# Odd attention: two score pairs moved into V's projection, bias transfers on SyncE; scatter weights moved to the last expert item

**Trace summary.** The page is one execution under the profiler, slowest core; times in us unless marked ns, Lnnn a source line. Parts: engine busy times, 40 slices in busy tenths (PEclk is TensorE's granted clock), DMA queues, the critical chain, the costliest instruction groups (busy, mean ns, idle before and its releaser), DMA issues.

```text
span 1946.6 us, 25802 instructions
## 1 busy us (share of the span) xinstructions
PE 1841.3 (95%) x9288; PEld 1467.2 (75%) x9288; DVE 1342.5 (69%) x1131; ACT 1098.5 (56%) x1037; POOL 83.6 (4%) x113
## 2 busy tenths in 40 slices
PE   4999988999999999977889999999999999999997
PEld 2856567788778888746768888888888888888885
DVE  3466536544654563264578888888888888888896
ACT  3234534434443352244467777777777777777774
POOL 2010003100000000021100000000000000000100
PEclk8999999999999999989899999999999999999999
DMA  9355877956455543331489999999999999999994
GB/s 351 137 220 217 316 202 237 342 186 193 153 191 178 193 152 128 99 76 29 156 308 378 371 384 361 395 375 374 383 365 387 373 376 382 363 391 363 379 394 154
DMA packets 261794, 535.83 MB, mean 275 GB/s; under 512 B 34177, under 2 KB 79409, under 8 KB 261729
## 3 DMA queue, kind: packets, MB, share of 16 engines
q1 hardware_dynamic: 236144, 502.85, 72.2%
q0 software_dynamic: 8176, 27.91, 4.2%
q10 hardware_dynamic: 17408, 4.20, 1.1%
HBM read 511.82 MB, written 23.07 MB: 275 GB/s over the span
## 4 chain that ended last, share of the span: by engine, by line
PE 88%; DVE 5%; ACT 3%; issue 2%; DMA 1%; ACTq 0%; SPq 0%; DVEq 0%
PE ps L1397 26%; PE ps L1399 25%; PE ps L1398 25%; PE ps L1589 2%; PE ps L1608 2%; PE ps L1415 2%; PE ps L1568 1%; PE ps L1835 1%; DVE wlo L924 1%; ACT whi L640 1%; DMA raw<-in_e_w_mod 1%; DVE neg_max L1061 1%; PE ps L1623 1%; DVE f_mod L977 1%; PE ps L1573 1%
## 5 line engine op out<-in xcount | busy, mean ns | idle before, releaser
L924 DVE TENSOR_TENSOR wlo<-raw,whi 128x2048 fp32r<-128x2048 f32 x428 | 979.0, 2292 | 319.1 <-ACT whi L640 318.7
L640 ACT ACTIVATE whi<-raw 128x2048 fp32r<-128x2048 f32 x428 | 819.4, 1918 | 387.4 <-PE ps L1399 377.2
L1397 PE MATMUL ps<-whi,hh 128*128 128x512 f32 x1504 | 597.6, 397 | 20.6 <-DVE wlo L924 6.1
L1399 PE MATMUL ps<-wlo,hh 128*128 128x512 f32 x1504 | 589.5, 392 | 0.0
L1398 PE MATMUL ps<-whi,hl 128*128 128x512 f32 x1504 | 589.1, 392 | 0.0
L1397 PEld LDWEIGHTS ps<-whi,hh 128*128 128x128 f32 x1504 | 285.0, 189 | 79.5 <-issue 14.2
L1399 PEld LDWEIGHTS ps<-wlo,hh 128*128 128x128 f32 x1504 | 284.7, 189 | 60.7
L1398 PEld LDWEIGHTS ps<-whi,hl 128*128 128x128 f32 x1504 | 285.4, 190 | 57.1
L1397 PE MATMUL ps<-whi,m_hth 128*128 128x512 f32 x448 | 178.1, 398 | 1.9 <-DVE m_htl L1333 1.9
L1399 PE MATMUL ps<-wlo,m_hth 128*128 128x512 f32 x448 | 178.1, 398 | 0.0
L1398 PE MATMUL ps<-whi,m_htl 128*128 128x512 f32 x448 | 178.0, 397 | 0.0
(11 more groups left out here) (236 smaller groups left out, 1492.0 us busy)
## 6 DMA issues: line engine op xcount, KB each, us to landing
raw<-in_o_w_gate SPq DMA_DIRECT2D x224, 512.0 KB, 5.4
raw<-in_o_w_up SPq DMA_DIRECT2D x224, 512.0 KB, 5.9
raw<-in_o_w_down SPq DMA_DIRECT2D x224, 512.0 KB, 5.3
raw<-in_e_w_mod SPq DMA_DIRECT2D x48, 512.0 KB, 9.0
raw<-in_o_w_mod SPq DMA_DIRECT2D x48, 512.0 KB, 6.2
raw<-in_e_w_gate SPq DMA_DIRECT2D x44, 512.0 KB, 4.0
raw<-in_e_w_up SPq DMA_DIRECT2D x44, 512.0 KB, 5.0
raw<-in_e_w_down SPq DMA_DIRECT2D x44, 512.0 KB, 4.3
```

Source lines behind the costliest of these rows:

```text
L640: act.activation(whi[:, n % SPLIT, :], raw[:, s % RAW, :], ACT.Copy).then_inc(hi_ready, 1)
L924: dve.tensor_tensor(wlo[:, n % SPLIT, :], raw[:, s % RAW, :], whi[:, n % SPLIT, :].bitcast(F32), ALU.subtract).then_inc(lo_ready, 1)
L1397: pe.matmul(out, lh, rh, start=start, stop=False)
L1399: return pe.matmul(out, lh, rl, start=False, stop=stop)
```

**Timings so far.**

| | before |
|---|---|
| median of 3 runs | 1949.58 us (1945.59 to 1951.35) |
| the profiled execution's own time | 1948.32 us |
| its span | 1946.6 us |
| TensorE (matmul) busy | 1841.3 us, 95% |
| VectorE busy | 1342.5 us, 69% |
| ScalarE busy | 1098.5 us, 56% |
| GpSimd busy | 83.6 us, 4% |
| chain that ended last | TensorE 88%, VectorE 5%, ScalarE 3% |

**Computes.**

```python
# odd mixer, latent queries; 16 heads of 64, 4 rows of 64 columns
q, k, v = split(h @ w_in, 3)
s_loc = where(col_in, q_row @ k_band + bias, NEG_INF)      # 256 local keys
s_ctx = q_row @ k_ctx                                      # 256 context keys
p = softmax(concat([s_loc, s_ctx]))
y = (p[..., :n_loc] @ v_band + p[..., n_loc:] @ v_ctx) @ w_out

# experts
top_val, top_idx = top_k(h @ w_router, 2)
gates = softmax(top_val) spread over the 8 experts
for e in range(8):
    out += gates[e] * ((silu(h @ w_gate[e]) * (h @ w_up[e])) @ w_down[e])
```

**Patch.** The last chunk of the odd projection uses banks 7, 4, 5, 6, so that banks 0 to 3 are free for the scores of the first two pairs, which TensorE makes between the two slots of that chunk. VectorE's maxima and ScalarE's exponentials of these pairs stand ahead of the drain of the chunk, and the attention starts its scores at the third pair. The bias transfers are issued by SyncE and not by ScalarE: the first four behind the fills of the output projection's weights, the others two by two, each two behind the maxima of the pair that used the buffers, and all of them between the first and the second two weight slots of the experts. `put` and `put_t` are made in the last item.

```diff
-ODD_BANKS = [..., (3, 4, 5, 6), (0, 1, 2, 7)]
+ODD_BANKS = [..., (3, 4, 5, 6), (7, 4, 5, 6)]

 # ScalarE, attention (exps() holds the waits and the two Exp of a pair, as before)
-                if at < pairs:
-                    ...
-                    ins.then_inc(s["p"], 1)
-                    if not plan["even"] and at + 2 < pairs:
-                        load_bias(2 * at + 4)
-                        load_bias(2 * at + 5)
+                if first <= at < pairs:
+                    exps(act, s, plan, p, at)
 # ScalarE, odd projection
             for n in range(6):
                 split_to(WIN1_S + 2 * n + 3)
+                if n == 5:
+                    for at in range(2):
+                        exps(act, attns[1], odd_plan, o_p, at)
...
-                if n == 3:
-                    act.wait_ge(bias["wrote"], 16)
-                    act.wait_ge(norms[3]["lo"], TILES)
-                    for u in range(4):
-                        load_bias(u)

 # SyncE
             fill_all(WOUT1_S, a["o_w_out"], 2)
...
+            def load_bias(u):
+                t, h = u // HEADS_O, u % HEADS_O
+                for r2 in range(2):
+                    row = 2 * t + r2
+                    src = bass.AP(bias_dram.tensor, ...)
+                    sp.dma_start(o_bias[r2 * GRID_W:(r2 + 1) * GRID_W, u % 4, :]..., src).then_inc(bias_landed[u % 4], 16)
-            gate_up_slots(MOE_S, 0, 0, 0)
+            sp.wait_ge(bias["wrote"], 16)
+            sp.wait_ge(norms[3]["lo"], TILES)
+            for u in range(4):
+                load_bias(u)
+            gate_up_slots(MOE_S, 0, 0, 0, (0, 1))
+            for u in range(4, 2 * HEADS_O):
+                if u % 2 == 0:
+                    sp.wait_ge(attns[1]["nm"], u // 2 - 1)
+                load_bias(u)
+            gate_up_slots(MOE_S, 0, 0, 0, (2, 3))

 # VectorE, odd projection (maxima() holds the bias add and the maximum of a pair, as before)
             for n in range(6):
                 split_to(WIN1_S + 2 * n + 3)
+                if n == 5:
+                    for at in range(2):
+                        maxima(attns[1], odd_plan, at)
...
-            attention(attns[1], odd_plan, o_p, o_pt)
+            attention(attns[1], odd_plan, o_p, o_pt, 2)

 # TensorE, odd projection
                 for half in range(2):
+                    if n == 5 and half == 1:
+                        for at in range(2):
+                            scores(attns[1], odd_plan, at)
                     s = WIN1_S + 2 * n + half
                     use(s)
                     for b in range(4):
+                        if n == 5 and half == 0 and b < 2:
+                            pe.wait_ge(gemms[1]["act"], 8 + 2 * b)
+                            pe.wait_ge(gemms[1]["dve"], 8 + 2 * b)

 # experts, VectorE: the four tensor_scalar and the add that make put
-            (ahead of value_load of the number of items)
+            def last_places(): ...
                 for c in range(1, CHUNKS_O):
                     step(i * CHUNKS_O + c - 1)
+                    if combines and c == 1:
+                        last_places()
 # experts, TensorE
             turn_chunk(0)
-            pe.wait_ge(router["picked"], 3)
-            for t in range(2):
-                ins = pe.transpose(ps[:, 6, t * P:(t + 1) * P], put[:, t, :], ident)
-            ins.then_inc(router["turned"], 1)
-            pe.wait_ge(router["copied"], 2)
...
+                    elif c == 3:      # last item only: the same wait and transposes
...
             down(MOE_S + 4, end, end, False, True, halves=True)
+            pe.wait_ge(router["copied"], 2)
 # experts, ScalarE: the copy to put_t
-            (ahead of value_load)
+                    if places and c == 3: ...   # last item only
```

More of the change, by code:

```diff
@@ L54 @@
 TURN_BANKS = (2, 3, 6, 0, 1, 5, 4, 2, 3, 6)
-ODD_BANKS = [(0, 1, 2, 7), (0, 1, 2, 7), (3, 4, 5, 6), (0, 1, 2, 7), (3, 4, 5, 6), (0, 1, 2, 7)]
+ODD_BANKS = [(0, 1, 2, 7), (0, 1, 2, 7), (3, 4, 5, 6), (0, 1, 2, 7), (3, 4, 5, 6), (7, 4, 5, 6)]
 WIN0_S = KD
@@ L381, in o_part, with exps, attention_act @@
             return o_sb[:, (g % 2) * N:(g % 2 + 1) * N]
-        def attention_act(act, s, plan, p, pt, mod_copy, split_to, load_bias, gate):
+        def exps(act, s, plan, p, at):
+            g, n = at // 4, nkeys(plan, at // 4)
+            act.wait_ge(s["nm"], at + 1)
+            if at >= 2:
+                act.wait_ge(s["t"], at - 1)
+            for i in range(2):
+                h = 2 * (at % 4) + i
+                ins = act.activation(buf(p, at % 2, i)[:, 0:n], ps[:, 2 * (at % 2) + i, 0:n], ACT.Exp,
+                                     bias=neg_max[:, g % 2, h:h + 1], accum_out=exp_sum[:, g % 2, h:h + 1])
+            if has_sink(plan, g):
+                h = 2 * (at % 4)
+                ins = act.activation(sink_exp[:, g % 2, h:h + 2], sink_arg[:, g % 2, h:h + 2], ACT.Exp)
+            ins.then_inc(s["p"], 1)
+        def attention_act(act, s, plan, p, pt, mod_copy, split_to, gate, first=0):
             pairs = 4 * plan["groups"]
@@ L510, in _, with gate_up_slots @@
             od = a["o_w_down"].rearrange("o e (b p) n -> p (o e b) n", p=P)
[L512 to L518, removed]
+            def gate_up_slots(s, turns, e, c, part=(0, 1, 2, 3)):
+                for x in part:
+                    w, half = (og, ou)[x // 2], x % 2
+                    dst = raw[:, (s + x) % RAW, :].rearrange("p (k n) -> p k n", n=N)
+                    k0 = e * KD + 4 * half
+                    fill(s + x, [(dst[:, k:k + 2], w[:, bass.ds(k0 + k, 2), c * N:(c + 1) * N]) for k in (0, 2)], turns)
             def down_slots(s, turns, e, c):
@@ L534, in next_item_slots @@
                 down_slots(MOE_S + 8, turn0 + CHUNKS_O - 1, e, CHUNKS_O - 1)
-            gate_up_slots(MOE_S, 0, 0, 0)
+            def load_bias(u):
+                t, h = u // HEADS_O, u % HEADS_O
+                for r2 in range(2):
+                    row = 2 * t + r2
+                    src = bass.AP(bias_dram.tensor, (h * ROW_SHIFTS + ROWS - 1 - row) * GRID_W * P + GRID_W - 1,
+                                  [[P - 1, GRID_W], [GRID_W * P, ROWS], [1, GRID_W]])
+                    sp.dma_start(o_bias[r2 * GRID_W:(r2 + 1) * GRID_W, u % 4, :].rearrange("p (k c) -> p k c", c=GRID_W),
+                                 src).then_inc(bias_landed[u % 4], 16)
+            sp.wait_ge(bias["wrote"], 16)
[8 more added lines that the diff above has]
+            gate_up_slots(MOE_S, 0, 0, 0, (2, 3))
             with sp.Fori(0, EXPERTS - 2) as i:
@@ L661, in rms @@
                                bias=eps[:, 0:1]).then_inc(signal, 1)
[L663 to L671, removed]
             def load_table(func):
@@ L781, in _ @@
             mod_copy(1, 7)
-            attention_act(act, attns[0], even_plan, qkv_p, qkv_pt, mod_copy, split_to, load_bias,
+            attention_act(act, attns[0], even_plan, qkv_p, qkv_pt, mod_copy, split_to,
                           lambda: gate(gates[0], f_gate, (0, 1), (2, 0)))
@@ L830, in _ @@
                     norm_hi(norms[3], (2, 3), f_mod, 2)
-                if n == 3:
-                    act.wait_ge(bias["wrote"], 16)
-                    act.wait_ge(norms[3]["lo"], TILES)
-                    for u in range(4):
-                        load_bias(u)
                 split_to(WIN1_S + 2 * n + 4)
-            attention_act(act, attns[1], odd_plan, o_p, o_pt, mod_copy, split_to, load_bias,
-                          lambda: gate(gates[3], m_gate, (0,), (2,)))
+            attention_act(act, attns[1], odd_plan, o_p, o_pt, mod_copy, split_to,
+                          lambda: gate(gates[3], m_gate, (0,), (2,)), 2)
             load_table(ACT.Sqrt)
@@ L887, in _, with item_steps @@
             silu_chunk(MOE_S + 1, 0, 0)
-            act.wait_ge(router["turned"], 2)
-            act.activation(put_t[:].rearrange("p t n -> p (t n)"), ps[:, 6, 0:2 * P], ACT.Copy).then_inc(router["copied"], 1)
             act.wait_ge(route_ready, 1)
             last = act.value_load(table[0:1, ITEM_COLS:ITEM_COLS + 1], min_val=EXPERTS - 1, max_val=ITEMS_MAX - 1)
-            def item_steps(i):
+            def item_steps(i, places=False):
                 for c in range(1, CHUNKS_O):
                     step(i * CHUNKS_O + c - 1, i if c == 1 else None)
+                    if places and c == 3:
+                        act.wait_ge(router["turned"], 2)
+                        act.activation(put_t[:].rearrange("p t n -> p (t n)"), ps[:, 6, 0:2 * P], ACT.Copy).then_inc(router["copied"], 1)
             with act.Fori(0, last) as i:
@@ L901, in _ @@
                 step(i * CHUNKS_O + CHUNKS_O - 1)
-            item_steps(last)
+            item_steps(last, True)
             end = last * CHUNKS_O + CHUNKS_O - 1
@@ L1046, in swiglu_all, with maxima @@
                 lo(first + 3 * chunks + 1, item_turns)
-            def attention(s, plan, p, pt):
+            def maxima(s, plan, at):
```

(75 more changed lines are left out.)

**Effect.** Run time went down by 0.5%.

| | before | after |
|---|---|---|
| median | 1948.45 us (8 runs, 1945.59 to 1951.35) | 1937.68 us (8 runs, 1935.01 to 1943.04) |
| ratio | | 0.995, 95% interval 0.9938 to 0.9963 |
| profiled execution | 1948.32 us, span 1946.6 | 1941.28 us, span 1939.6 |
| TensorE matmul busy | 1841.3 us | 1841.1 us |

The median fell by 10.8 us and the profiled executions differ by 7.0 us. The busy time of TensorE is the same; what changed is how long it stands still.

The account below looks back on a forecast made before the run. In the odd attention no engine was taken as full: TensorE waits for chains through VectorE and ScalarE. Gains of 5 (attention start), 9 (steady state) and 4 us (experts) sum to 18 off 1949.6: 1932 us, 8 in 10 between 1924 and 1940.

Parts of the forecast that it names:

- Start of the attention: Odd attention's start: two pairs' scores made during V's second half bring the first transposes from 835.31 to near 829.4; 5 us gained.
- Steady state: Odd attention's later pairs: with SyncE issuing bias transfers, a pair takes 4.3 instead of 5.0 us; 13 pairs, 9 us gained.
- The bias as the new limit: Odd attention, SyncE issuing: bias issue, landing, mask, and bias and maximum limit two pairs to some 7.8 us.
- Start of the experts: Before the second gate/up chunk: without the scatter weights' wait, TensorE starts at 977.9 instead of 982.2; 4 us gained.
- In the last item VectorE's 1.6 us fits beside TensorE: Experts' last item: VectorE's 1.6 us of moved work fits beside TensorE's work.
- opposite case: Attention: SyncE's bias transfers land after over 5 us, a pair costs 5.7, 9 to 15 us lost: 1956 us; slower: 0.02.

**Why the prediction's range held, and where three of its steps failed.**

The main cause of the outcome: the two score pairs made during V's projection start the attention 6 us earlier in the trace, and with them alone, bias transfers left on ScalarE, the kernel took 1941.12 us against 1948.3, 7.2 us less. With the transfers on SyncE too it took 1938.77 us. The move of the scatter weights added nothing that holds: alone it took 1948.43 us, ratio 1.0001 (0.9992 to 1.0011), because it wins about 4.5 us at the experts' start and loses 6.2 in the last item. The whole came to 1937.68 us, ratio 0.995 (0.9938 to 0.9963). The forecast was 1932 us between 1924 and 1940, from a sum of 18 us where 10.8 were measured: the way and the range held, and the centre was 5.7 us too low.

- **Start of the attention, 5 us: right.** The forecast had the third pair's bias and maximum at 832.8 us instead of 837.9, behind a split of VectorE that stays; the bias add came at 831.82 behind that split of 2.29 us. The first transposes of P were put at 829.4 and came at 828.54. The forecast did not count the clock: from 826 to 838 us the granted clock was 0.74 before and 1.00 after. What share of the 7.2 us that is was not tried.
- **Steady state, 9 us: the term was mis-sized.** It was said that the transfers' issue on ScalarE delays its copy of P, then `hh`, then VectorE's `hl` and next maximum, and that a pair goes from 5.0 to 4.3 us. A pair took 4.29 us after ((883.31 - 827.48) / 13). But the 5.0 us before were read from one group of four pairs late in the attention; over the same 13 steps a pair took 4.63 ((893.53 - 833.30) / 13), an early group of four 4.1 ((857.80 - 841.41) / 4). That leaves 4.4 us in the traces, of which the move of the transfers has 2.25: the 13 steps took 60.2 us before, 58.4 with the early pairs alone and 56.2 with SyncE issuing too. Timed on the chip, the move was worth 2.4 us (1941.12 to 1938.77), not clear of the two intervals. The path was a real one: between those last two kernels VectorE's waits for `hh` fell from 9.1 to 6.5 us. But most of the 13.2 us of issue that ScalarE was freed of was slack: its waits for VectorE's maximum grew from 27.1 to 37.5 us.
- **The bias as the new limit: wrong.** Issue, landing, mask and maximum were said to limit two pairs to 7.8 us (the four terms add up to 7.6). In the trace VectorE waited for masked bias 3.4 us in all, in 4 waits. Leaving out all transfers behind the first four was tried on the kernel that has the copy to `put_t` one chunk later: a pair took 4.03 us in the trace for 4.33, and the kernel 1929.91 us for 1929.35. So the bias costs 0.3 us a pair at most. What is left in the trace is the chain maximum, exponentials, scores, transposes, copy, and once a group `hl`, whose wait for `hh` is 1.92 us at its longest (3.2 before), and the next maximum stands behind it.
- **Start of the experts, 4 us: right.** VectorE's split was forecast for 975.5 us, and TensorE's first product behind it for 977.9 instead of 982.2. With the move of the scatter weights alone they came at 975.19 and 977.54, TensorE's wait shrank from 5.4 to 2.1 us, and the chunks ran 4.46 us ahead.
- **"In the last item VectorE's 1.6 us fits beside TensorE": true, and the wrong engine was looked at.** VectorE's operations did fit. The prediction put the rest of the move at nothing and did not ask what ScalarE's copy of 0.4 us would wait for. It was placed behind ScalarE's work for the fourth chunk, and ScalarE came there ahead of TensorE, so it waited 7.07 us for the transposes and split no weights; TensorE then idled 4.59 us and ran its next products at the half clock, 0.63 us each for 0.39. In the trace two chunks lost 7.4 us. With the copy one chunk later and nothing else changed the kernel took 1929.35 us, 8.3 us less, ratio 0.9898 (0.9881 to 0.9914) to before.

The step that failed most is thus the last: 7 to 8 us of a sum of 18. With that copy out of the way the whole change gave 19 us (1948.3 to 1929.35), so the sum was near for a kernel that does not have this stall, but that is luck, as its terms missed both ways: early pairs 7.2 where 5 was said, transfers 2.4 where 9 was said, and 9.4 where 4 was said for the experts (1938.77 us without the move of the scatter weights, 1929.35 with it and the later copy). The trace of the move alone puts 4.5 of those 9.4 at the experts' start, and the traces of these two kernels 5.0. Another 3.7 us between these two traces stand ahead of the experts, where both kernels run the same instructions, 2.6 of them in the attention's end. How much of that the medians of 4 runs hold is not settled; the runs of each spread by 4 to 5 us.

On the transfers, the Trainium skill, "DMA: Bandwidth & Descriptors", section "Issuing engines are not separate DMA queues", states that transfers begun by different engines run on the same 16 DMA engines, and that starting them on several engines only saves the time of issuing them. The traces agree: the transfers landed in 2.3 us (median) from SyncE and 2.4 from ScalarE. The forecast's opposite case, transfers landing late because SyncE issues them, did not come about.

**What to carry to other kernels.**

Work that is moved into a steady pipeline has to be placed by each engine's lead, not by the number of the loop turn: an engine that runs ahead of another will wait as long as its lead for what the other makes in the same turn (7.07 us of a turn of 17 here), and it stops feeding the others while it waits. Ask of every moved instruction what it waits for and where its engine would have been by then; put the consumer one turn later if its result isn't needed. And take the pace of a loop from the whole stretch, since one group of slow turns priced a step at 9 us that gave 2.4.

**What the runs showed of the hardware.**

The changed kernel, and the same kernel with the copy to `put_t` one chunk later, run the same instructions up to the experts, and yet the clock at the attention's end differed between their two traces. The windows of the changed kernel (us, busy and instructions of PE, PEld, DVE, ACT, POOL, clock, DMA, GB/s):

```profile
883.00:900.00 17.00, 12.46 (x118) 10.26 (x115) 8.07 (x13) 5.72 (x15) 1.45 (x2) 0.80 0.60 201
```

The granted clock, as a share of 2.4 GHz, is 0.80 there and was 1.00 over the same 17 us with the later copy; from the last pair's scores to the gate's broadcast passed 16.5 us (883.31 to 899.78) and 13.7 us (883.81 to 897.49). A gain of 2 to 3 us in such a stretch can't be told from one trace. The Trainium skill, "TensorE: Matmul & The Clock Gate", section "What's actually happening", says that where the clock switches varies from run to run of the same kernel; these two traces agree.

The idle time of 4.59 us in the last item came in a stretch that had run at 2.4 GHz (granted clock 1.00 over the 17 us before), and the products behind it took 0.63 us for 0.39, those of the 1.2 GHz level. Some twelve of them ran 0.43 us apart and not 0.23. The idle time and these products come to about 7 of the 7.4 us that the two chunks lost.
